# Dilated attention stage: projections of one head pair interleaved on TensorE with the attention of the pair before, k and v held twice, one-block units

## The chip, the cores and the metric

One core of a Trainium2 chip runs the whole program in one launch. The metric is the device time of one execution in microseconds. The kernel before takes 4474.52 us (median of 3 runs, 4471.94 to 4477.66).

TensorE (PE) multiplies into PSUM, VectorE (DVE) and ScalarE (ACT) move data out of PSUM and do the elementwise work, GpSimd (POOL) and the sync engine (SP) issue DMAs here. Each engine runs its own instruction list in order and the engines meet at semaphores.

## The reference, cut to what matters

The program is one step of a hybrid decoder layer over 2048 prompt tokens and 32 sample tokens. The stage that changes computes, for 3 groups of 8 heads of size 64 with (window, dilation) of (128, 1), (512, 4) and (2048, 16), the projections q, k, v = xn @ W_in and then sliding attention with a linear bias:

```python
def _dilated_prompt(q, k, v, window, dil, slopes):
    ...   # tokens regrouped by stride into blocks of 128, each with the block before it
    valid = (delta >= 0) & (delta <= nk) & ~(first & (c < A_BLOCK))
    bias = -slopes[:, None, None] * (dil * delta).astype(jnp.float32)
    s = jnp.einsum('nbqhd,nbkhd->nbhqk', qb, kk).astype(jnp.float32) * A_SCALE + bias
    s = jnp.where(valid[None, :, None], s, -jnp.inf)
    lse = jax.nn.logsumexp(s, axis=-1)
    p = jnp.exp(s - lse[..., None]).astype(v.dtype)
    o = jnp.einsum('nbhqk,nbkhd->nbqhd', p, vv)
    ...
```

The last k and v rows of each group (128, 512 and 2048 tokens) are outputs too (`win0/1/2_prompt`), and so are the sample windows `win0/1/2_sample`: copies of the state tensors moved up by 4 rows, 64 MB for group 2 alone.

## The kernel before

The program is a list of stages: norm, latents, `stage_dilated`, gates, latent attention, sample parts, join, project, output. The order on every engine is written out by hand, and each stage ends before the next begins.

`stage_dilated` works on 12 head pairs (two heads of 64 side by side, 128 columns), four per group. All of xn, transposed and split into a high and a low part (`xT`), lies in SBUF. For a pair n the body does, in this order on TensorE:

- v: four projections of 512 tokens (`project(0, k)`), each 8 chunks of 3 matmuls (`split_matmul`, lines 109 to 111), into the four banks of `S`; then the 32 sample tokens (`sample`, 24 small matmuls);
- k: the same, with the v that ScalarE has staged in `qT` turned 128 x 128 at a time (line 714) into `T` and from there into `v`; then sample;
- q: the same, with the last k tiles turned for the window output (line 731), copied to `knat`, which lies in `sm[1]` and, for group 2, in `raw[1]` too;
- attention in 8 units of two blocks: `scores` (line 745), DVE adds bias and takes the row maximum (`mask`, line 648), ACT takes exp (line 592), TensorE turns the weights (`turns`, line 763), ACT and DVE copy them to `pT` (599, 662), TensorE multiplies with v (`values`, line 781), DVE copies the result to one of four buffers `rec` (668, 669) and SP stores it (line 520).

So within a pair the projections come first and the attention second, and the next pair begins when the attention has ended. In groups 0 and 1 most blocks see two blocks of keys (nk = 2); in group 2 every block sees one (nk = 1).

The DMAs of the stage: SP loads the weights (`raw`, line 479, 512 KB each), the bias (488), and stores v (493 to 498; for group 2 it is 1 MB in 2048 rows of 512 bytes), k (507), sample rows (515) and the records (520, 66 KB per block, 128 rows of 528 bytes). All of these go through one hardware queue. POOL issues the copies of the sample windows (`move`, line 542), through the software queue: for pairs 0 to 7 one copy of 4088 KB when the first v projection of the pair is done and one when the first k projection is done; for pairs 8 to 11 two copies (group 1: 4064 KB, group 0: 992 KB) when the first v projection is done. Each DMA adds 16 to its semaphore when it has landed.

`mask` waits, before it writes row maxima to a `rec` buffer, until that buffer's last record is stored (`rec_stored`), and in unit 1 until the k rows that lie in `sm[1]` are stored (`kn_stored`).

Of the kernel before, what the change touches and what calls it, by code (L numbers as in the profile page):

```python
# [26 lines left out]
F32 = mybir.dt.float32  # L27
F32R = mybir.dt.float32r
I32 = mybir.dt.int32
ALU = mybir.AluOpType  # L30
# [4 lines left out]
P = 128  # L35
# [357 lines left out]
def stage_dilated(nc, t, xT, xs, ident, copied):  # L393

    with ExitStack() as ctx:
        m = Mem(nc, ctx, "dil")
        raw = [m.sb(f"raw{b}", [P, KC, P]) for b in range(2)]
        w = [[m.sb(f"w{b}_{h}", [P, KC, P], F32R) for h in ("hi", "lo")] for b in range(2)]
        qT = m.sb("qT", [P, SEQ])
        kT = m.sb("kT", [P, SEQ])
        v = m.sb("v", [P, NT, VW])
        sm = [m.sb(f"sm{b}", [P, 2, 2, 2 * P]) for b in range(2)]
        pT = [m.sb(f"pT{b}", [P, 4, P]) for b in range(2)]  # L410
        neg = [m.sb(f"neg{b}", [P, 2, 2]) for b in range(2)]
# [3 lines left out]
        S = m.ps("S", [P, 4, 512])  # L415
        T = m.ps("T", [P, 2, 4, P])
        O = m.ps("O", [P, 2, 2, 256])

        raw_in = [m.sem(f"raw_in{b}") for b in range(2)]
        bias_in, ones_set = m.sem("bias_in"), m.sem("ones_set")  # L420
        w_hi, w_lo = m.sem("w_hi"), m.sem("w_lo")
        q_ready, k_ready, vT_ready, v_ready, hs_ready = (
            m.sem(n) for n in ("q_ready", "k_ready", "vT_ready", "v_ready", "hs_ready"))
        q_out, k_out, vT_out, v_out, hs_out = (m.sem(n) for n in ("q_out", "k_out", "vT_out", "v_out", "hs_out"))
        kn_ready, kn_out = m.sem("kn_ready"), m.sem("kn_out")
        kn_stored = [m.sem("kn_stored_sm"), m.sem("kn_stored_raw")]
        v_stored, hs_stored = m.sem("v_stored"), m.sem("hs_stored")
        s_ready, masked, negated, exped = (m.sem(n) for n in ("s_ready", "masked", "negated", "exped"))
        t_ready, t_out_a, t_out_b = m.sem("t_ready"), m.sem("t_out_a"), m.sem("t_out_b")
        pv_ready, rec_out = m.sem("pv_ready"), m.sem("rec_out")  # L430
        rec_stored = [m.sem(f"rec_stored{b}") for b in range(4)]
        sp_ticks, dve_ticks = m.sem("sp_ticks"), m.sem("dve_ticks")
        NU = NT // 2
        KN_TILES = [min(w_, SEQ) // P for w_, _ in GROUPS]
        KN = [-(-n // 4) for n in KN_TILES]
        KN_BASE = [sum(4 * KN[h] for h in range(g)) for g in range(NG)]


        ORDER = ((2, 0), (1, 1), (0, 0))

        def each_pair(eng, body):

            body(0, 0, 0, False)
            for g in range(NG):
                with eng.Fori(0 if g else 1, 3 if g == NG - 1 else 4) as hp:
                    body(g, hp, hp + 4 * g, False)
            body(NG - 1, 3, 4 * NG - 1, True)

        def knat(k):

            if k < 2:
                return sm[1][:, k, :, :].rearrange("p h c -> p (h c)").rearrange("p (s c) -> p s c", c=P)
            return raw[1][:, 4 * (k - 2):4 * (k - 1), :]

        def kn_stores(g, hp, place):

            here = [min(2, KN[h]) if place == 0 else max(0, KN[h] - 2) for h in range(NG)]
            return hp * here[g] + 4 * sum(here[:g]) + here[g]

        def blocks(g, u):  # L460

            nb = NT // GROUPS[g][1]
            return [(s, 2 * u + s, 2 * u + s - ((2 * u + s) % nb > 0), 1 + ((2 * u + s) % nb > 0)) for s in range(2)]
# [8 lines left out]
        with nc.Block() as block:  # L472
            @block.sync
            def _(sp):
                def load(n, o):

                    which, b = ORDER[o]
                    src = t["w_in"][:, ds(n * P + which * QKV, P)]
                    sp.dma_start(raw[b][:, :, :], src.rearrange("(c p) n -> p c n", p=P)).then_inc(raw_in[b], 16)

                load(0, 0)
                load(0, 1)

                def body(g, hp, n, last):
                    held(sp, w_lo, n * 3 + 1, sp_ticks)
                    load(n, 2)
                    held(sp, masked, n * NU, sp_ticks)
# [1830 lines left out]
```

## Time and profile before

| | before |
|---|---|
| time, median of 3 runs | 4474.52 us |
| span of the profiled execution (its own time is given as this span alone) | 4485.9 us |
| `stage_dilated` in it | 201.8 to 1612.9 us, 1411.1 us |
| of these, pairs 0 to 7 (groups 0 and 1) | 907.0 us |
| of these, pairs 8 to 11 (group 2) | 504.1 us |
| TensorE busy over the span | 3613.9 us, 81% |

The span is 11.4 us over the median of the runs. In the rows below, "busy" of a matmul is from its start to a modelled end, and matmuls overlap; the distance between two starts is what one costs when they follow each other. PEclk is the granted clock of TensorE, 1.0 being 2.4 GHz and 0.5 being 1.2 GHz. Times in windows are counted from the start of the span.

### The profile page before, as it was taken

What the parts mean: (1) busy time and instruction counts of PE and PEld (TensorE: products, weight loads), DVE (VectorE), ACT (ScalarE), POOL (GpSimd) and SP (SyncE); (2) the same over time, 40 slices, a digit from 0 to 9 for tenths busy, and PEclk for the clock granted to TensorE, in tenths of its full rate; (3) what the DMA queues carried; (4) which work ended last, traced back from release to release, by engine and by line L of the source; (5) the groups of instructions that cost most, each with busy time, mean ns of one, the idle gap of its engine ahead of it and who ended that gap; (6) DMA issues with size and microseconds to landing.
All of it is one profiled execution on the core that took longest, in us unless ns stands there. A gap on an engine that the chain in (4) does not pass through costs nothing. (4 is left out here: it accounts for less than half of the span.)

```text
span 4485.9 us, 57605 instructions
## 1 busy us (share of the span) xinstructions
PE 3613.9 (81%) x19368; PEld 3042.1 (68%) x19368; DVE 1323.0 (29%) x3598; ACT 943.0 (21%) x1830; POOL 366.5 (8%) x470
## 2 busy tenths in 40 slices
PE   4899999999888979999899999972444478517989
PEld 3777777787777868888766777751444477416967
DVE  4122222222211121000055555541212122384333
ACT  4322222222211221111134444430000111001021
POOL 0000000000000000000000000002222333102300
PEclk7899999999888879999999999995555556558999
DMA  3233223332222221212110000015553222365534
GB/s 103 96 102 102 95 93 116 106 96 89 80 87 83 75 71 57 71 57 69 70 20 11 12 12 12 12 32 177 190 189 101 68 54 60 122 228 183 182 118 124
DMA packets 312510, 406.73 MB, mean 91 GB/s; under 512 B 74665, under 2 KB 272010, under 8 KB 307034
## 3 DMA queue, kind: packets, MB, share of 16 engines
q1 hardware_dynamic: 278154, 249.11, 18.4%
q0 software_dynamic: 24976, 151.29, 9.6%
q10 hardware_dynamic: 9216, 4.20, 0.3%
q8 instruction: 96, 1.57, 0.2%
q14 instruction: 68, 0.56, 0.0%
HBM read 317.28 MB, written 175.28 MB: 110 GB/s over the span
## 5 line engine op out<-in xcount | busy, mean ns | idle before, releaser
L109 PE MATMUL dil_S<-all_xT_hi,dil_w_hi 128*128 128x512 f32 x1152 | 465.6, 404 | 17.9 <-DVE dil_w_lo L621 17.9
L111 PE MATMUL dil_S<-all_xT_hi,dil_w_lo 128*128 128x512 f32 x1152 | 456.8, 397 | 0.0
L110 PE MATMUL dil_S<-all_xT_lo,dil_w_hi 128*128 128x512 f32 x1152 | 456.4, 396 | 0.0
L109 PE MATMUL gate_ps<-all_xT_hi,gate_w_hi 128*128 128x512 f32 x768 | 306.6, 399 | 10.3 <-DVE gate_w_lo L891 10.3
L111 PE MATMUL gate_ps<-all_xT_hi,gate_w_lo 128*128 128x512 f32 x768 | 305.0, 397 | 0.0
L110 PE MATMUL gate_ps<-all_xT_lo,gate_w_hi 128*128 128x512 f32 x768 | 304.0, 396 | 0.0
L1173 PE MATMUL mla_S<-mla_k,mla_q 96*128 96x512 f32 (+3 forms) x640 | 285.6, 564 | 15.0 <-ACT mla_p L1060 8.4
L1201 PE MATMUL mla_O<-mla_v,mla_pT 128*128 128x66 f32 x2176 | 265.2, 271 | 2.6 <-DVE mla_pT L1120 1.7
L109 PEld LDWEIGHTS dil_S<-all_xT_hi,dil_w_hi 128*128 128x128 f32 x1152 | 222.3, 193 | 62.1 <-DVE dil_w_lo L621 18.0
L1201 PEld LDWEIGHTS mla_O<-mla_v,mla_pT 128*128 128x128 f32 x2176 | 258.7, 192 | 5.0 <-DVE mla_pT L1120 2.6
L111 PEld LDWEIGHTS dil_S<-all_xT_hi,dil_w_lo 128*128 128x128 f32 x1152 | 221.0, 192 | 48.4
L110 PEld LDWEIGHTS dil_S<-all_xT_lo,dil_w_hi 128*128 128x128 f32 x1152 | 221.9, 193 | 44.2
L1402 PE MATMUL sdil_tS<-late_ident,sdil_st 128*32 128x128 f32 x24 | 6.6, 412 | 264.4 <-DVE sdil_st L1323 264.4
L1109 DVE TENSOR_REDUCE mla_stat<-mla_S 128x1 f32<-128x1024 f32 (+2 forms) x192 | 175.4, 913 | 101.7 <-PE mla_S L1173 97.3
L1308 POOL TENSOR_TENSOR sdil_prod<-sdil_qb,sdil_kv 128x1536 f32<-128x1536 f32 x32 | 108.4, 3419 | 1105.6 <-DMA sdil_kv<-in_state_win 1105.6
L592 ACT ACTIVATE dil_sm<-dil_sm,dil_neg 128x256 f32<-128x256 f32 (+1 forms) x384 | 145.7, 450 | 235.2 <-DVE dil_neg L654 234.9
L648 DVE CUSTOM_DVE_ANT_0 dil_sm<-dil_S,dil_bias 128x256 f32<-128x256 f32 (+1 forms) x384 | 117.7, 363 | 253.2 <-PE dil_S L745 177.7
L781 PE MATMUL dil_O<-dil_v,dil_pT 128*128 128x66 f32 x1200 | 183.3, 315 | 9.7 <-ACT dil_pT L599 9.7
L1060 ACT ACTIVATE mla_p<-mla_S,mla_stat 128x1024 f32<-128x1024 f32 (+2 forms) x192 | 166.2, 866 | 108.6 <-DVE mla_stat L1111 108.6
L781 PEld LDWEIGHTS dil_O<-dil_v,dil_pT 128*128 128x128 f32 x1200 | 180.4, 235 | 11.4 <-ACT dil_pT L599 11.4
L763 PE MATMUL dil_T<-all_ident,dil_sm 128*128 128x128 f32 x600 | 101.5, 315 | 104.6 <-ACT dil_pT L599 96.8
L1402 PEld LDWEIGHTS sdil_tS<-late_ident,sdil_st 128*32 128x32 f32 x24 | 2.2, 122 | 265.6 <-DVE sdil_st L1323 265.1
(276 smaller groups left out, 6325.8 us busy)
## 6 DMA issues: line engine op xcount, KB each, us to landing
out_win_sample<-in_state_win POOLq DMA_DIRECT2D x16, 4088.0 KB, 15.0
sdil_kv<-in_state_win SPq DMA_DIRECT2D x72, 512.0 KB
scr_gates<-gate_out POOLq DMA_DIRECT2D x24, 1040.0 KB, 4.5
sdil_qb<-scr_hs SPq DMA_DIRECT2D x32, 768.0 KB
dil_raw<-in_w_in SPq DMA_DIRECT2D x36, 512.0 KB, 4.2
proj_gm<-scr_gates SPq DMA_DIRECT2D x40, 416.0 KB, 3.3
out_win_sample<-in_state_win POOLq DMA_DIRECT2D x4, 4064.0 KB, 2.3
scr_oa<-dil_rec SPq DMA_DIRECT2D x192, 66.0 KB, 1.6
```

Source lines behind the costliest of these rows:

```text
L109: pe.matmul(out, w[0], x[0], start=first, stop=False)
L110: pe.matmul(out, w[0], x[1], start=False, stop=False)
L111: return pe.matmul(out, w[1], x[0], start=False, stop=last)
L592: last = act.activation(part, part, ACT.Exp, bias=neg[b][:, s, h:h + 1])
L648: last = dve.tensor_tensor_reduce(sm[b][:, s, h, 0:nk * P], S[:, 2 * b + h, s * 2 * P:(s * 2 + nk) * P], bias[:, h, (2 - nk) * P:2 * P], 1 ...
L763: last = pe.transpose(T[:, s, h * nk + k, :], sm[u % 2][:, s, h, k * P:(k + 1) * P], ident[:, :])
L781: last = pe.matmul(O[:, u % 2, s, h * 66:(h + 1) * 66], pT[s][:, h * nk + k, :], v[:, j0 + k, h * 66:(h + 1) * 66], start=(k == 0), stop=( ...
L1060: act.activation(p[u % 2][:, 0:nk * P], s2[:, 0:nk * P], ACT.Exp, bias=stat[u % 2][:, 1:2], scale=B_SCALE).then_inc(exped, 1)
L1109: dve.tensor_reduce(stat[b2][:, 0:1], s2[:, 0:nk * P], AX.X, ALU.max).then_inc(maxed, 1)
L1173: last = pe.matmul(S[:, 2 * (u % 2) + a // 4, 0:width], q96[0:NOPE + ROPE, i * P:(i + 1) * P], k96[0:NOPE + ROPE, (j + a) * P:(j + a) * P ...
L1201: last = pe.matmul(O[:, u % 2, 0:VB], pT[u % 2][k // 4][:, k % 4, :], v[:, j + k, :], start=k == 0, stop=k == nk - 1)
L1308: pool.tensor_tensor(prod[tk % 2][:, :, :], qb[f][:, tk, :, :], kv[f][:, tk, :, 0, :], ALU.mult).then_inc(prod_ready, 1)
```

## The change

The work of a pair is cut into 24 ticks. In superstep s (0 to 12) tick t does on TensorE: half of one projection of pair s (12 matmuls; v in ticks 0 to 7, k in 8 to 15, q in 16 to 23, with the sample matmuls behind ticks 7, 15 and 23), then, for pair s - 1, `turns` of block t - 2, `scores` of block t, and `values` of block t - 3. The v tiles are turned in ticks 9 and 10, the k tiles from tick 18 on. The attention thus lies in ticks 0 to 18 of the superstep behind its projections, and superstep 12 has attention alone.

For this k and v are held twice (`kT[2]`, `v[2]`), v is staged in the new pair's `kT`, the projections go to two banks `J`, the scores to two banks `S` (one per head, so one block at a time), units are of one block, and `rec` is four buffers of one block where it was four of two. `raw` is one buffer where it was two; `knat` lies in `sm[0]` and `sm[1]`. All loops are written out, so the instruction lists hold every tick. POOL's code is the same but for the second v buffer: it still waits for the first v projection of a pair, and for the first k projection.

The core of the diff (SP, DVE and TensorE by tick; ACT and `empty_turned` follow the same ticks):

```diff
-        rec = [m.sb(f"rec{b}", [P, 2, REC]) for b in range(4)]
+        RING = 4
+        rec = [m.sb(f"rec{b}", [P, REC]) for b in range(RING)]
...
+        TICKS = 24
+        TURN_LAG, VALUE_LAG = 2, 3
+        V_TICK, KN_TICK = 9, 18
+        KEY_TICKS = (11, 12, 14, 16)
...
+                def load(i):
+
+                    n, o = i // 3, i % 3
+                    col = ORDER[o] * QKV + n * P
+                    waits(sp, w_lo, i)
+                    sp.dma_start(raw[:, :, :], t["w_in"][:, col:col + P].rearrange("(c p) n -> p c n", p=P))\
+                        .then_inc(raw_in, 16)
...
+                def tick_of(s, tick):
+                    o, k, half = tick // 8, tick // 2 % 4, tick % 2
+                    if s < PAIRS:
+                        if k == 1 and half == 1 and s * 3 + o + 2 < PAIRS * 3:
+                            load(s * 3 + o + 2)
+                        if tick == V_TICK + 3:
+                            store_v(s)
+                        if 0 <= tick - KN_TICK - 1 < KN[group(s)]:
+                            store_k(s, tick - KN_TICK - 1)
+                    if s > 0 and 0 <= tick - VALUE_LAG - 1 < NU:
+                        store_record(s - 1, tick - VALUE_LAG - 1)
+                    if tick == 20 and 0 < s < PAIRS:
+                        load_bias(s)
...
+                def mask(n, u):
+
+                    c, nk = n * NU + u, block(n, u)[1]
+                    dve.wait_ge(s_ready, c + 1)
+                    if u == 0:
+                        dve.wait_ge(bias_in, n * 16 + 16)
+                        for place in range(2):
+                            waits(dve, kn_stored[place], 16 * kn_before(n + 1, place))
+                    if u >= 2:
+                        dve.wait_ge(t_ready, SLOT["p", n, u - 2] + 1)
+                    waits(dve, rec_stored[c % RING], c // RING * 16)
...
+                def scores(n, u):
+
+                    g, c = group(n), n * NU + u
+                    j0, nk = block(n, u)
+                    if u == 0:
+                        pe.wait_ge(q_out, n * 4 + 4)
+                        pe.wait_ge(k_out, n * 4 + 4)
+                    waits(pe, masked, c)
...
+                def tick_of(s, tick):
+                    o, k, half = tick // 8, tick // 2 % 4, tick % 2
+                    if s < PAIRS:
+                        project(s, o, k, half)
+                    if s > 0 and 0 <= tick - TURN_LAG < NU:
+                        turns(s - 1, tick - TURN_LAG)
+                    if s > 0 and tick < NU:
+                        scores(s - 1, tick)
+                    if s < PAIRS and V_TICK <= tick < V_TICK + 2:
+                        for j in range(2):
+                            turn_values(s, 2 * (tick - V_TICK) + j)
+                    if s > 0 and 0 <= tick - VALUE_LAG < NU:
+                        values(s - 1, tick - VALUE_LAG)
```

ACT takes the high part of the next weights (`high`) in ticks 1, 9 and 17 behind that tick's exp, DVE the low part (`low`) behind that tick's `record`. In group 1 and group 2 `store_v` and `store_k` write the same rows as before.

## Rows read from the trace of the kernel before

**Rows 1.** Busy by stretch: length, PE, PEld, DVE, ACT, POOL, PEclk, DMA, GB/s.
```profile
201.80:1108.80 907.00, 864.92 (x4957) 722.64 (x4957) 223.81 (x831) 218.07 (x450) 8.13 (x16) 0.96 0.32 103
1108.80:1612.90 504.10, 424.75 (x2210) 362.70 (x2209) 95.77 (x428) 91.56 (x222) 4.91 (x8) 0.81 0.23 80
502.10:542.90 40.80, 33.45 (x275) 29.55 (x275) 23.24 (x96) 20.07 (x44) 0.00 (x0) 0.95 0.08 23
1182.30:1233.90 51.60, 32.22 (x189) 29.16 (x188) 17.85 (x97) 15.56 (x44) 0.00 (x0) 0.58 0.25 77
```

**Rows 2.** Timeline of TensorE, pair 2: start, length, line, tile. Sample, projection, v turned.
```profile
453.31 0.39 PE L111 MATMUL dil_S<-all_xT_hi,dil_w_lo 128*128 128x512 f32 x1
453.53 0.22 PE L109 MATMUL dil_O<-dil_w_hi,all_xs_hi 128*32 128x128 f32 x1
...
454.98 0.44 PE L109 MATMUL dil_S<-all_xT_hi,dil_w_hi 128*128 128x512 f32 x1
...
460.52 0.60 PE L714 MATMUL dil_T<-all_ident,dil_qT 128*128 128x128 f32 x4
460.87 0.48 PE L109 MATMUL dil_S<-all_xT_hi,dil_w_hi 128*128 128x512 f32 x1
461.19 0.39 PE L110 MATMUL dil_S<-all_xT_lo,dil_w_hi 128*128 128x512 f32 x1
```

**Rows 3.** Timeline of TensorE, attention of pair 2, units 0 to 2 (nk = 2).
```profile
509.79 1.06 PE L763 MATMUL dil_T<-all_ident,dil_sm 128*128 128x128 f32 x8 [0.41 <-ACT dil_pT L599]
510.69 1.45 PE L781 MATMUL dil_O<-dil_v,dil_pT 128*128 128x66 f32 x12
512.07 1.13 PE L745 MATMUL dil_S<-dil_kT,dil_qT 64*128 64x256 f32 x8
513.70 1.06 PE L763 MATMUL dil_T<-all_ident,dil_sm 128*128 128x128 f32 x8 [0.49 <-ACT dil_pT L599]
```

**Rows 4.** Timeline of TensorE, attention of pair 8 (nk = 1), around its stall.
```profile
1206.11 1.09 PE L763 MATMUL dil_T<-all_ident,dil_sm 128*128 128x128 f32 x4 [16.84 <-ACT dil_pT L599]
1206.98 1.81 PE L781 MATMUL dil_O<-dil_v,dil_pT 128*128 128x66 f32 x8
1208.73 1.24 PE L745 MATMUL dil_S<-dil_kT,dil_qT 64*128 64x128 f32 x8
```

**Rows 5.** What VectorE's mask (line 648) waited for over the span.
```profile
  DMA out_win_prompt<-dil_sm: 71.4, 4
```

**Rows 6.** Timeline of POOL: the window copies of pairs 2 and 8.
```profile
438.11 0.50 POOL L542 DMA_DIRECT2D out_win_sample<-in_state_win  x1 [88.87 <-PE dil_S L111]
1116.99 1.34 POOL L542 DMA_DIRECT2D out_win_sample<-in_state_win  x2 [89.36 <-PE dil_S L111]
```

**Rows 7.** DMA in stretches 438:446, 1118:1198, 1164:1196: queues; issues to landing.
```profile
out_win_sample<-in_state_win POOLq DMA_DIRECT2D x1, 4088.0 KB, 14.6
...
out_win_sample<-in_state_win POOLq DMA_DIRECT2D x1, 992.0 KB, 79.8
out_win_prompt<-dil_v SPq DMA_DIRECT2D x1, 1024.0 KB, 41.5
...
q0 software_dynamic: 26, 1.69, 12.2%
q1 hardware_dynamic: 26, 0.01, 0.1%
```

**Rows 8.** Timeline of SP's DMA issues, pair 8; then a record store of pair 2.
```profile
1158.56 0.59 SPq L498 DMA_DIRECT2D out_win_prompt<-dil_v  x1
1159.51 36.16 SPq L479 DMA_DIRECT2D dil_raw<-in_w_in  x1
...
513.58 0.89 SPq L520 DMA_DIRECT2D scr_oa<-dil_rec  x2
```

**Rows 9.** Records and weights: DMA issue to landing (min/median/max; pair 2's median).
```profile
DMA to landing us min/median/max: 1.6/1.6/3.5
...
dil_raw<-in_w_in SPq DMA_DIRECT2D x3, 512.0 KB, 3.9
```

More of the change, by code:

```diff
@@ L439, in stage_dilated @@
[L439 to L463, printed above, removed]
+        def group(n):
+            return n // 4
+        def turn_slots():
+            at, count = {}, 0
+            for s in range(PAIRS + 1):
+                for tick in range(TICKS):
+                    if s > 0 and 0 <= tick - TURN_LAG < NU:
+                        at["p", s - 1, tick - TURN_LAG] = count
+                        count += 1
+                    if s < PAIRS and V_TICK <= tick < V_TICK + 2:
+                        for j in range(2):
+                            at["v", s, 2 * (tick - V_TICK) + j] = count
+                            count += 1
+                    if s < PAIRS and 0 <= tick - KN_TICK < KN[group(s)]:
+                        at["k", s, tick - KN_TICK] = count
+                        count += 1
+            return at
@@ L465, in tokens, with kn_before, block @@
+        SLOT = turn_slots()
+        def kn_before(n, place):
+            return sum((KN[group(p)] + 1 - place) // 2 for p in range(n))
+        def block(n, u):
+            nb = NT // GROUPS[group(n)][1]
+            nk = 1 + (u % nb > 0)
+            return u - (nk - 1), nk
         def tokens(g, j, count=1):
@@ L470, in tokens, with each_tick @@
             return slice(start, start + d * (count * P - 1) + 1, d)
-        with nc.Block() as block:
-            @block.sync
-            def _(sp):
[L475 to L487, printed above, removed]
-                    sp.dma_start(bias[:, :, :], t["alibi"][g, :, ds(hp * 2, 2), :]).then_inc(bias_in, 16)
-                    held(sp, v_out, (n + 1) * 4, sp_ticks)
-                    win = t[f"win{g}_prompt"][0]
-                    col = ds(hp * P, P)
+        def each_tick(tick_of, start=None, finish=None):
+            for s in range(PAIRS + 1):
+                if start:
+                    start(s)
+                for tick in range(TICKS):
+                    tick_of(s, tick)
+            if finish:
+                finish()
@@ L500, in body @@
-                    if not last:
-                        held(sp, w_lo, n * 3 + 3, sp_ticks)
-                        load(n + 1, 0)
-                    for k in range(KN[g]):
-                        tiles = min(4, KN_TILES[g])
-                        held(sp, kn_out, KN_BASE[g] + hp * KN[g] + k + 1, sp_ticks)
-                        rows = slice(k * 4 * P, (k * 4 + tiles) * P)
-                        sp.dma_start(win[rows, 0, col].rearrange("(s p) c -> p s c", p=P), knat(k)[:, 0:tiles, :])\
-                            .then_inc(kn_stored[k // 2], 16)
@@ new lines, in turns @@
+                def turns(n, u):
+                    i, c, nk = SLOT["p", n, u], n * NU + u, block(n, u)[1]
+                    pe.wait_ge(exped, c + 1)
+                    waits(pe, t_out[i % 2], i // 2)
+                    for h in range(2):
+                        for k in range(nk):
+                            last = pe.transpose(T[:, i % 2, h * nk + k, :], sm[u % 2][:, h, k * P:(k + 1) * P],
+                                                ident[:, :])
+                    last.then_inc(t_ready, 1)
@@ L808, in stage_gates @@
+                each_tick(tick_of)
 def stage_gates(nc, t, xT, xs):
```

513 lines of the change are left out of this document (249 added, 264 removed).

## The prediction

> **What bounds the kernel now.** I read the page first: TensorE is busy 81% of the span, and the dilated stage is 1411 us of it. The windows split the stage at the first projection of each pair: eight pairs of groups 0 and 1 take 907.0 us, 113.4 each, and the four of group 2 take 504.1 us, 126.0 each, though their attention has about half the matmuls, since every block sees one block of keys [rows 1]. Within pair 2 the projections are a solid block and the attention is 40.8 us; in pair 8 the attention is 51.6 us at a mean clock of 0.58 [rows 1]. So TensorE bounds the projections at full clock, and the attention is bounded by TensorE's own short matmuls with small gaps for the chain scores, mask, exp, turns, copy, values. In units 1 to 2 of pair 2 turns begin every 3.91 us (509.79 to 513.70), with gaps of 0.4 to 0.5 us [rows 3].
>
> The third thing is a transfer. In each pair of group 2 the mask stood still for a DMA, 71.4 us in four waits [rows 5]; in pair 8 TensorE lost 16.84 us by it, and then went on at half clock (eight values matmuls from 1206.98 to 1208.73, 0.22 us each, where twelve took 1.38 us, 0.115 each, at full clock) [rows 3, 4]. That wait starts with POOL's window copies: issued at 1116.99, they landed 79.8 us later [rows 6, 7]. From 1164 to 1196 the two queues moved 26 packets each, 1.69 MB against 0.01 MB: that is 65 KB packets of the copy and 512-byte packets of SP's queue, one against one. 26 in 32 us is one in 1.2 us, or one in 2.4 us on each of two DMA engines, if it is two. The bulk of the copy sits on few engines, and whatever SP has sent to them gets one small packet through per large one. The v store of 1 MB, issued at 1158.56, needed 41.5 us to land, the weight load behind it was not even taken for 36.16 us, and the k stores that the mask waits for came after that [rows 7, 8]. In the kernel before only this store meets the copy, because all other stores of a pair lie in its attention, when POOL is silent. This is what the change must be read against.
>
> **The change, part by part.** Sums are made in the profiled execution (span 4485.9 us, 11.4 over the median); I add the difference to the median.
>
> *TensorE's work per superstep, if nothing waits.* A projection matmul costs 0.227 us (453.31 to 453.53 is one step, and so the 288 of a pair are 65.4 us). A sample projection is 453.53 to 454.98, 1.5 us, three of them 4.5. Four v tiles turned cost 0.35 (460.52 to 460.87) and 0.09 over the normal step on the way back (460.87 to 461.19 against 0.227): 0.44, four times 1.8 [rows 2]. Of the attention, eight turns cost 0.90 (509.79 to 510.69), twelve values 1.38, so 16 cost 1.84, and eight scores, ending 1.13 us after their first start, some 0.85 [rows 3]: 3.6 us for two blocks, 1.8 for one, 28 us for 16 blocks in group 0. A block with nk = 1 has half the turns and values and scores between half and all of 0.43: 0.23 + 0.46 + 0.4 = 1.08, so 17.4 for a pair of group 2 and 26 for one of group 1 (12 blocks of one kind, 4 of the other). What the trace doesn't show is a switch from projections to 64-row scores and back four times a tick. Nearest is the 0.09 of the turned tiles; I take 0.2 a tick, 3 us a superstep, and for the range 0 to 8 us. Hand-overs at ticks 8 and 16, where the next projection needs the bank just being emptied (a copy by ACT behind that tick's exp), and the two `T` buffers in ticks 9 and 10, I put at 2 us. That gives 105 us with group 0's attention, 103 with group 1's, and 96 with group 2's (its k tiles cost 1.8 more). DVE and ACT are no bound: DVE was busy 23.2 us and ACT 20.1 in those 40.8 us [rows 1], and now they have 75 us for it. Against 113.4 and 126.0 this is the gain that the change aims at, 8 to 10 us on the first pairs and 23 to 30 on the last, where it would also remove the half clock. S being one buffer and the chain being three ticks long costs nothing, since a tick has 2.72 us of projection (12 x 0.227) in it.
>
> *The DMAs, moved.* Record stores used to be issued with POOL silent. Now the stores of pair s - 1 lie in ticks 4 to 19 of superstep s, and POOL's copies still start with the first v projection of pair s (end of tick 1) and the first k projection (end of tick 9). `mask` of block u waits for the record of block u - 4, stored one tick before: DVE ends record 0 some 0.8 us after tick 3, the issue and 1.6 us of landing [rows 8, 9] bring it to 2.8 us, and the mask is due 4 us after that tick (2.72 of projection, turns, scores). So undisturbed there is about 1.2 us to spare; with a copy under way there is none. Behind the waiting mask stand on DVE the `pT` copies and records, and TensorE's `scores` of the next tick waits for `masked`, with the projections behind it in the same list. A DMA stall therefore stops the projections too.
>
> *Supersteps 1 to 7.* Ticks 0 to 3 are short of turns and values: they end at about 3.6, 6.8, 10.4 and 15.1 us, then 4.7 us each. The first v projection is done at 6.3. The copy starts some 4 us later and needs 14.6 us from issue to landing [rows 7], so it ends at about 24. Load 3s + 2 is issued at about 11.5 (an estimate: block 1's scores end at 6.8, then mask, exp, high part and low part in turn, about 1.2 us each), inside the copy, and record 0 at about 16, behind it in the same queue; both land at 26 to 27. Scores of block 5, due at 23, then start at 27.8: 5 us lost. The second copy comes at ticks 9 to 12 and catches record 6 or 7 in the same way: 6 us (the mask is due 4 us behind the tick's start, the copy lasts 13 to 14). With 2 us for a lower clock after each gap taken together, 13 us per superstep. The bounds are 0 and 16.
>
> *Supersteps 8 to 11.* The copy of groups 1 and 0 starts as early, and in pair 8 its last piece landed 83 us after the first v projection (about 1114.3, pair 8 having begun at 1108.8) [rows 1, 6, 7], so it ends at 6.3 + 83 = 89. The load issued at 11.5 has 1024 rows of 512 bytes, 64 for each of 16 engines, and on the slow ones 32 at most pass in that time, so record 0 behind it lands at about 91, the mask of block 4 is done at 92, and scores of block 5, due at 22.5, start then: 70 us lost, and 2.5 us for a clock that has fallen (as after the 17 us stall of [rows 4]). If the load gets ahead of the copy, only the records are slow, eight packets on each engine at 2.4 us, 19 us a record: block 7's mask is the last to be held and tick 8's scores start at 91 instead of 37: 54 us. I take 70, as the issue falls behind the start of the copy by a microsecond or two. The old stall of 17 us and the half clock of group 2 go, and what comes late next is this. The v store at tick 12 and the k stores then find free engines.
>
> *The ends.* Superstep 0 has no attention: 65.4 + 4.5 + 1.8 and small waits, 73 us. Superstep 12 has attention alone with nothing to cover the chain, 18 ticks of about 2 us (values at half clock as in [rows 4], DVE's mask, copies and record about 1.8 us a block): 38 us.
>
> *The sum.* 73 + 4 x (105 + 13) + 3 x (103 + 13) + (103 + 72.5) + 3 x (96 + 72.5) + 38 = 73 + 472 + 348 + 175.5 + 505.5 + 38 = 1612 us, against 1411.1 before: 201 us more. With the hand-overs rounded down a little I forecast 4474.5 + 196 = 4670 us. Everything else (the unrolled instruction lists, POOL's two more sets of memset, the smaller `raw`) I put at nothing: no idle time of TensorE in these rows has such a cause, and a late load has the slack of five ticks when no copy is running; if fetching did show, it would be gaps of TensorE with no releaser.
>
> **A rule weighed.** The rows show one small packet per large one between queues [rows 7]. The Trainium skill, "DMA: Bandwidth & Descriptors", section "Queues, rings and completion order", says that an engine goes round its queues and drains a whole packet, typically 9 to 17 descriptors, before it switches. By that rule SP's eight rows per engine and record would pass in one turn, and the stalls would nearly vanish (rival 1). The 26 against 26 speak against it here. "Perfetto Trace Analysis", section "Optimization Strategy", says that regimes with different limits may gain by being interleaved; that is the 9 to 30 us per pair above, and it leaves out that the second regime's stores come into the first one's transfers.
>
> **Rivals.** (1) Small packets pass in groups of eight or more per turn: then a record costs 2.4 us more instead of 19, the load lands by 28 us, and a superstep loses about 6 us in each kind. 73 + 4 x 111 + 3 x 109 + 110 + 3 x 104 + 38 = 1304: 107 us less, 4368 us, faster. It decides where a record lands within about 4 us of its tick's end. Against it stand the equal packet counts. (2) No collision at all, because record stores spread over engines that the copies leave free: 73 + 4 x 105 + 3 x 103 + 103 + 3 x 96 + 38 = 1231, 180 us less, 4295 us. Against it: the v store was sent to all engines and most of it did not land for 36 us. The same time would come if the stores slipped between the copies. (3) The collision only in group 2, where the large packets sit on two engines for 80 us, and not in supersteps 1 to 7, where each engine has a few: 4670 - 91 = 4579 us; in the range. (4) Worse: the forecast and besides a switching cost of 0.6 us a tick or records that land in 3.5 us (the longest seen [rows 9]) in most ticks, which costs up to 0.8 us a tick: 11 x 16 x 0.6 = 106 us, 4776 us. (5) The change doesn't do what it says, the attention not overlapping since each engine's list blocks at once: then it would be one-block units in series, in effect (4) again.
>
> **How the numbers follow.** The forecast with its milder forms (rival 3, or 54 in place of 70 us, 4 x 16 = 64 less) has a chance of 0.76, rival 1 has 0.08, rival 2 has 0.05, rival 4 with 5 has 0.09, and 0.02 is for no change by a mixture. The range takes in the bounds: down 64 for the records alone and 76 of the 91 of supersteps 1 to 7 gives 4530; up 11 x 5 = 55 for switching and 25 for longer copies gives 4750. Faster by over 0.2%, which is about what a measurement of this kernel can tell from no change, 0.13; within it 0.02; slower 0.85.
>
> **What would show it.** In the profile after: mask (in DVE) waiting for a DMA of `dil_rec`, about 70 us once in each of supersteps 8 to 11 and 5 to 8 us twice in each of 1 to 7; ACT's high part waiting for `dil_raw` in the same places; supersteps of 116 to 118 and then 168 to 175 us; TensorE at full clock in what is left, with starts of projection matmuls 0.227 us apart and ticks of 4.7 us. Wrong would be: record stores landing in 2 to 4 us during a copy (rival 1 or 2), ticks over 5.3 us with no DMA in sight (rival 4), or the copies themselves getting longer or starting later than 4 us after the first v projection.

## The result and the profile after

| | before | after | ratio |
|---|---|---|---|
| time, median | 4473.23 us (4 runs, 4468.07 to 4477.66) | 4693.66 us (4 runs, 4693.02 to 4694.23) | 1.0495, 95% interval 1.0481 to 1.0508 |
| span of the profiled execution | 4485.9 us | 4691.5 us | |
| dilated stage in it | 1411.1 us | 1630.7 us | |

The change makes the kernel 4.95% slower, 220 us by the medians. The dilated stage alone is 219.6 us longer; the other stages together are 3060.8 us in place of 3074.8 us (the profiled execution of before was some 11 us above its median). The forecast was 4670 us.

The page of the kernel after names the wait in its list of costliest groups. The columns are busy time, mean, then idle time of the engine just before the group and what ended it:

```profile
L809 PE MATMUL dil_S<-dil_kT,dil_qT 64*128 64x256 f32 (+1 forms) x768 | 172.1, 531 | 310.0 <-DVE dil_rec L717 309.8
L717 DVE CUSTOM_DVE_ANT_0 dil_sm<-dil_S,dil_bias 128x256 f32<-128x256 f32 (+1 forms) x384 | 125.1, 363 | 832.2 <-DMA scr_oa<-dil_rec 440.9
```

Line 717 is the mask, line 809 the scores. The mask stood 440.9 us for the store of a record; before, it stood 71.4 us for the k store and never for a record [rows 5]. TensorE stood 309.8 us in front of its scores for that mask.

By stretch (length; PE, PEld, DVE, ACT, POOL busy; PEclk; DMA share; GB/s): superstep 2 (attention of group 0), superstep 6 (group 1), superstep 9 (group 2), and the stage. These stand against [rows 1].

```profile
391.30:507.40 116.10, 110.04 (x632) 87.84 (x629) 32.34 (x129) 28.23 (x57) 1.00 (x2) 0.96 0.31 100
860.70:980.80 120.10, 114.75 (x616) 89.40 (x613) 31.58 (x129) 27.14 (x57) 1.00 (x2) 0.97 0.32 100
1281.00:1449.80 168.80, 102.07 (x555) 82.02 (x553) 27.11 (x131) 24.54 (x58) 1.22 (x2) 0.80 0.18 61
201.70:1832.40 1630.70, 1315.97 (x7164) 1044.12 (x7164) 362.21 (x1559) 319.09 (x684) 13.03 (x24) 0.89 0.25 83
```

Superstep 9 has 66.7 us without TensorE work. Its timeline, first TensorE around tick 5, then POOL, SP and DVE. Compare the copy's start with [rows 6], and the place of the old stall with [rows 4]:

```profile
1303.73 0.38 PE L820 MATMUL dil_T<-all_ident,dil_sm 128*128 128x128 f32 x2
1370.77 0.81 PE L809 MATMUL dil_S<-dil_kT,dil_qT 64*128 64x128 f32 x4 [66.66 <-DVE dil_rec L717]
...
1288.45 1.31 POOL L580 DMA_DIRECT2D out_win_sample<-in_state_win  x2 [179.28 <-PE dil_J L111]
...
1281.46 1.26 SPq L558 DMA_DIRECT2D scr_hs<-dil_hs  x3
1292.07 0.40 SPq L495 DMA_DIRECT2D dil_raw<-in_w_in  x1
1297.16 82.54 SPq L538 DMA_DIRECT2D scr_oa<-dil_rec  x4
...
1370.20 0.29 DVE L717 CUSTOM_DVE_ANT_0 dil_sm<-dil_S,dil_bias 128x128 f32<-128x128 f32 x1 [73.07 <-DMA scr_oa<-dil_rec]
```

The superstep began at 1281.0. POOL issued the copies at 7.5 us into it, SP the weight load at 11.1 and the first record at 16.2. The mask of block 4 waited 73.07 us for that record, and TensorE, which had gone on until the scores of block 5, 66.66 us. Over the kernel, records landed after (issue to landing, min/median/max; before as in [rows 9]):

```profile
DMA to landing us min/median/max: 1.6/1.6/74.2
```

The v store, which needed 41.5 us before [rows 7], now comes after the copy has ended and lands quickly:

```profile
out_win_prompt<-dil_v SPq DMA_DIRECT2D x1, 1024.0 KB, 5.5
```

### The profile page after: what moved, and what is told of

Its sections match the earlier page's. It is cut to its first block and busy times, and to the rows that moved or that the text cites. A ratio compares the mean times of both kernels' runs of the same rounds, so it can differ in the third digit from the quotient of the medians.

```text
span 4691.5 us, 56983 instructions
## 1 busy us (share of the span) xinstructions
PE 3587.7 (76%) x19368; PEld 2950.9 (63%) x19368; DVE 1366.1 (29%) x3898; ACT 950.8 (20%) x1842; POOL 366.7 (8%) x474
## 3 DMA queue, kind: packets, MB, share of 16 engines
q8 instruction: 130, 2.13, 0.2%
## 5 line engine op out<-in xcount | busy, mean ns | idle before, releaser
L109 PE MATMUL dil_J<-all_xT_hi,dil_w_hi 128*128 128x512 f32 x1152 | 481.8, 418 | 21.0 <-DVE dil_w_lo L692 17.6
L111 PE MATMUL dil_J<-all_xT_hi,dil_w_lo 128*128 128x512 f32 x1152 | 459.8, 399 | 0.0
L110 PE MATMUL dil_J<-all_xT_lo,dil_w_hi 128*128 128x512 f32 x1152 | 458.5, 398 | 0.0
L809 PE MATMUL dil_S<-dil_kT,dil_qT 64*128 64x256 f32 (+1 forms) x768 | 172.1, 531 | 310.0 <-DVE dil_rec L717 309.8
L717 DVE CUSTOM_DVE_ANT_0 dil_sm<-dil_S,dil_bias 128x256 f32<-128x256 f32 (+1 forms) x384 | 125.1, 363 | 832.2 <-DMA scr_oa<-dil_rec 440.9
L663 ACT ACTIVATE dil_sm<-dil_sm,dil_neg 128x256 f32<-128x256 f32 (+1 forms) x384 | 156.6, 455 | 807.6 <-DVE dil_neg L723 807.6
L809 PEld LDWEIGHTS dil_S<-dil_kT,dil_qT 64*128 64x128 f32 x768 | 88.2, 270 | 350.3 <-DVE dil_rec L717 318.9
L109 PEld LDWEIGHTS dil_J<-all_xT_hi,dil_w_hi 128*128 128x128 f32 x1152 | 223.4, 194 | 74.0 <-DVE dil_w_lo L692 17.7
L111 PEld LDWEIGHTS dil_J<-all_xT_hi,dil_w_lo 128*128 128x128 f32 x1152 | 221.5, 192 | 50.8
L110 PEld LDWEIGHTS dil_J<-all_xT_lo,dil_w_hi 128*128 128x128 f32 x1152 | 223.0, 194 | 40.4
L836 PEld LDWEIGHTS dil_O<-dil_v,dil_pT 128*128 128x128 f32 x1200 | 162.8, 206 | 50.3 <-issue 49.5
```

What stands on the lines that cost most here:

```text
L109: pe.matmul(out, w[0], x[0], start=first, stop=False)
L110: pe.matmul(out, w[0], x[1], start=False, stop=False)
L111: return pe.matmul(out, w[1], x[0], start=False, stop=last)
L663: last = act.activation(part, part, ACT.Exp, bias=neg[u % 2][:, h:h + 1])
L717: last = dve.tensor_tensor_reduce(sm[u % 2][:, h, 0:nk * P], S[:, h, 0:nk * P], bias[:, h, (2 - nk) * P:2 * P], 1.0, LOWEST, ALU.add, ALU. ...
L809: last = pe.matmul(S[:, h, 0:nk * P], qT[r, tokens(g, u)], kT[n % 2][r, tokens(g, j0, nk)], start=True, stop=True)
```

## The experiments

The theory to be tested has three parts. DMA engines take packets of different queues in turn, one for one. The copies for pairs 8 to 11 put 65 KB packets on two engines for 80 us. The new order puts record stores and weight loads beside them, and the four-deep ring of records carries the delay to DVE and from there to TensorE. Times of the experiments are medians; the ratio is to the kernel before, run on the same chip, with its 95% interval. e2, e3 and e4 were run twice, e7 nine times, the others four times.

| run | what is different | time, us | ratio (interval) |
|---|---|---|---|
| after | | 4693.66 | 1.0495 (1.0481 to 1.0508) |
| e1_spread | after, copies of groups 1 and 0 one row at a time | 4440.06 | 0.9925 (0.9900 to 0.9950) |
| e2_thin | after, those copies in small packets, still two engines | 4553.42 | 1.0178 (1.0145 to 1.0211) |
| e3_nocopies | after, no window copies | 4357.13 | 0.9739 (0.9707 to 0.9771) |
| e4_before_nocopies | before, no window copies | 4391.89 | 0.9817 (0.9784 to 0.9850) |
| e5_ring8 | after, eight record buffers | 4550.11 | 1.0169 (1.0144 to 1.0194) |
| e6_spread_ring8 | after, e1 and e5 together | 4353.35 | 0.9723 (0.9704 to 0.9743) |
| e7_late | after, copies in a later stage | 4498.60 | 1.0052 (1.0038 to 1.0066) |
| e8_before_late | before, copies in a later stage | 4524.02 | 1.0109 (1.0087 to 1.0131) |
| e9_before_spread | before, copies as in e1 | 4386.72 | 0.9806 (0.9787 to 0.9825) |
| e10_load_other_queue | after, q's weight load in ScalarE's queue | 4653.21 | 1.0402 (1.0382 to 1.0422) |
| e11_contiguous_scores | e6, scores read columns side by side | 4300.37 | 0.9612 (0.9593 to 0.9631) |

**Spreading the copy (e1).** The copy of group 1 covers two sample rows per DMA, and its outermost size of 2 put it on two engines. One row per DMA lets it use 16 (its packets then take 85% of the time of 16 engines from 1225 to 1243).

```diff
-                    move(1, i * 2, 2, slice(0, kept[1]))
-                    move(0, i * 2, 2, slice(0, kept[0]))
+                    for half in range(2):
+                        move(1, i * 2 + half, 1, slice(0, kept[1]))
+                        move(0, i * 2 + half, 1, slice(0, kept[0]))
```

> The changed kernel with the window copies of groups 1 and 0 issued for one sample row at a time (four DMAs a pair, each able to use all or half of the 16 engines) where it was two rows at a time (two engines each). My theory: the 64 to 68 us stall at tick 5 of supersteps 8 to 11 comes from small packets waiting behind 65 KB packets on the two engines of the copy; spread over 16 engines the copy ends after about 15 us and leaves a stall like that of supersteps 1 to 7, 1.5 to 8 us. So about 240 us less than the changed kernel: 4455 us (4435 to 4475). Rival, the stall is due to one-block records and the four-deep ring alone: no change, 4690 us.

Measured 4440.06 us, 254 us less than after. Superstep 9:

```profile
1217.10:1324.50 107.40, 102.45 (x555) 82.24 (x553) 27.12 (x131) 24.57 (x58) 1.97 (x4) 0.97 0.32 96
```

168.8 us became 107.4. The same bytes at the same moment, on more engines, cost 5 us of TensorE gap in place of 67. The rival (the ring and the one-block records alone) is out: nothing in the ring was changed. That the ring has a part in it e5 shows. That edit alone makes the changed kernel 0.75% faster than the kernel before.

**Small packets on the same two engines (e2).** Does it matter that the copy sits on two engines, or that its packets are large? Here k and v are copied by DMAs of their own, so that no long run can be formed.

```diff
-                    pool.dma_start(t[f"win{g}_sample"][ds(b, count), rows].rearrange("b i c n -> b i (c n)"),
-                                   old.rearrange("b i c n -> b i (c n)")).then_inc(copied, 16)
+                    new = t[f"win{g}_sample"][ds(b, count), rows]
+                    for c in range(2):
+                        pool.dma_start(new[:, :, c, :], old[:, :, c, :]).then_inc(copied, 16)
```

> The changed kernel with the same copies of groups 1 and 0 still two rows at a time, on two engines, but k and v columns as DMAs of their own, so that the packets are 2 KB and not 65 KB. My theory (queues take turns packet by packet, so a small packet waits for one packet of the other queue): the copy still lasts some 80 to 95 us, but a record of 8 packets per engine then loses under 1 us, the stall falls from 67 us to under 5, and the time is 4435 us (4415 to 4465). Rival, bytes or bandwidth of the copy on its two engines or in HBM hold SP's queue, whatever the packets: stall of 60 us or more stays, 4690 us.

Measured 4553.42 us: neither 4435 nor 4690, and outside the expected range. The gap at tick 5 fell from 67 us to 5.9 to 8.5, where under 5 was expected, and others came later in the superstep. A stretch of 12 us late in superstep 8, when the v store was under way:

```profile
DMA packets 394, 0.68 MB, mean 56 GB/s; under 512 B 14, under 2 KB 260, under 8 KB 394
...
q0 software_dynamic: 134, 0.55, 11.1%
q1 hardware_dynamic: 260, 0.13, 3.6%
...
scr_oa<-dil_rec SPq DMA_DIRECT2D x1, 66.0 KB, 14.8
```

The copy moves 134 packets of 4 KB (0.55 MB / 134), 67 per engine, one in 0.18 us; the 260 of SP's queue are a record's on all 16 engines and, for most of the time, one of the v store for each one of the copy. So the turn-taking held, and its price per small packet went with the size of the large one: 0.18 us in place of 2.4. My sum had counted the record's 8 packets only. The load's 64 and the v store's 128 per engine stand ahead of records too, and 128 x 0.18 = 23 us is longer than the ring lasts; the record above landed after 14.8 us. The number of engines did not stay at two in every superstep. In stretches of 15 us early in superstep 9 and in superstep 10 the copy took 25.1% and 11.9% of the time of 16 engines, that is four engines and two:

```profile
q0 software_dynamic: 459, 1.52, 25.1%
...
q0 software_dynamic: 179, 0.73, 11.9%
```

Superstep 10, on two engines, is the clean comparison: its gap at tick 5 was 8.5 us against 66.7 with large packets, some 8 times shorter, though each of the two engines moved nearly the same (0.73 MB in 15 us, 24 GB/s; 65 KB in 2.4 us, 27 GB/s). So the theory stands and the bandwidth rival is out. Supersteps 8 and 10, on two engines, took 151.4 and 146.7 us, superstep 9, on four, 122.4.

**No copies (e3 and e4).** The window copies are left out of the changed kernel and of the kernel before; the rows of the sample windows that they fill are not written.

```diff
-                with pool.Fori(0, DB) as b:
-                    pool.wait_ge(vT_ready, b * 4 + 1)
-                    move(2, b, 1, slice(0, kept[2] // 2))
...
```

> The changed kernel with all sample window copies left out (those output rows are not written), to read the change without any copy beside it. My theory: no wait of the mask for a record over 1 us anywhere; supersteps 1 to 4 of 109 us, 5 to 7 of 115, 8 of 115, 9 to 11 of 100; 4693 less 4 x 67, less 7 x 6, less 5 for the clock: 4380 us. My prediction's floor of 105, 103 and 96 us would give 4310 us. Rival, copies are not the cause: 4690 us.

> The kernel before with all sample window copies left out. My theory: its only collision is the v store of group 2, so four stalls of 17 us go and the half clock behind them in part: 4 x 17 to 4 x 25, so 4475 - 70 to 4475 - 100: 4390 us. Its difference to the changed kernel without copies is what interleaving alone is worth: by my prediction's terms 4390 - 4310 = 80 us, by the superstep lengths read from the profile after about 10 us. Rival: interleaving alone is a loss, that is this one faster than the changed kernel without copies by more than 10 us.

Measured 4357.13 and 4391.89 us. Without copies the changed kernel is 35 us faster than the old one. e4 came out as expected (4390); e3 is 23 us under the 4380 expected, its supersteps being up to 3 us shorter than expected. Supersteps 1, 5 and 9 of e3:

```profile
275.10:381.30 106.20, 106.08 (x631) 85.05 (x628) 32.33 (x130) 29.45 (x57) 0.00 (x0) 1.00 0.11 30
700.70:813.70 113.00, 112.43 (x615) 87.57 (x613) 31.26 (x130) 27.41 (x56) 0.00 (x0) 1.00 0.11 32
1154.20:1253.90 99.70, 99.62 (x555) 80.17 (x553) 27.23 (x131) 24.55 (x58) 0.00 (x0) 1.00 0.19 52
```

TensorE is busy all of the time at full clock. This is the floor of the new order: 106.2, 113.0 and 99.7 us. 337 us of the changed kernel's time (4693.66 - 4357.13) hang on copies that take no TensorE time; in the kernel before it is 81 us (4473.23 - 4391.89).

**A deeper ring (e5), and both repairs (e6).**

```diff
-        RING = 4
+        RING = 8
```

> The changed kernel with eight record buffers where it has four; the copies stay as they are. My theory: the mask of block u then waits for the record of block u - 8. The copies of supersteps 1 to 7 last 13 us, three ticks, and are covered: superstep lengths fall to those without copies, 106 and 113 us (4 x 9.6 + 3 x 6.8 = 59 us less). In supersteps 8 to 11 the stall starts at tick 9 and not at tick 5, so about 48 us in place of 67 (72 less in all). 4693 - 131 = 4562 us (4545 to 4585). Rival, the weight load behind the copy holds ScalarE and so the stall even earlier, or the ring is not what the mask waits for: 4650 us or more.

> Both repairs: copies of groups 1 and 0 one sample row at a time, and eight record buffers. My theory: every copy now ends within 17 us and the ring covers it, so the time is that of the changed kernel without any copy, 4357 us, or up to 10 us over it: 4362 us. Rival, the copies cost TensorE time in other ways too (loads, v and k stores, shared engines): more than 20 us over 4357, that is 4380 us or more.

Measured 4550.11 us and 4353.35 us. With eight buffers the gaps in supersteps 1 to 7 are gone, and in 8 to 11 the stall begins at tick 9 and is 40.9, 48.6, 48.8 and 49.0 us long (48 expected). Eight buffers of one block are as many blocks as the four buffers of two in the kernel before: the change had itself halved the ring. With both, supersteps 2, 6 and 9 with all copies running are as long as without any:

```profile
381.50:487.80 106.30, 106.18 (x631) 85.05 (x628) 32.63 (x129) 28.23 (x57) 1.00 (x2) 1.00 0.34 109
813.80:926.90 113.10, 112.53 (x617) 87.69 (x614) 31.92 (x129) 27.14 (x57) 1.00 (x2) 1.00 0.33 106
1154.30:1254.10 99.80, 99.72 (x557) 80.25 (x554) 27.21 (x131) 24.55 (x58) 1.97 (x4) 1.00 0.34 104
```

The rival that copies cost TensorE time by other ways is out. e6 computes everything and beats both kernels: 2.8% under the kernel before, 7.3% under the changed one (4353.35 / 4693.66).

**The copies in another stage (e7 and e8).** POOL issues them in the latent attention, one every eight units.

```diff
+                for n in range(3 * DB):
+                    pool.wait_ge(exped, n * step + 1)
+                    b, part = n // 3, n % 3
+                    if part < 2:
+                        move(2, b, slice(part * (kept[2] // 2), (part + 1) * (kept[2] // 2)))
+                    else:
+                        move(1, b, slice(0, kept[1]))
+                        move(0, b, slice(0, kept[0]))
```

> The changed kernel with all window copies taken out of the dilated stage and issued by GpSimd in the latent attention stage, one every eight units (32 copies, each over 8 or 16 engines), where TensorE works and the DMA queues carry 12 GB/s. Records stay four deep. My theory: the dilated stage as without copies, and the later stage covers them with its six record buffers of 3.9 us units: 4357 to 4370 us, 4363 expected. Rival, the collision moves along with the copies and is paid there: 4400 us or more.

> The kernel before with its window copies moved in the same way. My theory: the time of the kernel before without copies, 4392 us, plus up to 10: 4397 us, so that the difference to the changed kernel with late copies, 34 us or 0.8%, is what interleaving is worth once the DMAs are out of the way. Rival: moving the copies costs here as well, 4420 us or more.

Measured 4498.60 and 4524.02 us: both expectations missed, the rivals hold. The dilated stage of e7 has the lengths of e3. The collision moved along: in the latent attention of e7 DVE waits for the stores of that stage's records, in e3 it has no such wait. The columns are waiter, awaited, us in total, times, longest, from 2130 to 2900 us.

```profile
DVE mla_S L1160 <- DMA scr_ob<-mla_rec: 53.1, 8, 8.0
DVE mla_stat L1162 <- DMA scr_ob<-mla_rec: 23.3, 5, 6.7
```

The stage from its first matmul to its last, in e7 and then in e3 (length; PE, PEld, DVE, ACT, POOL busy; PEclk; DMA share; GB/s):

```profile
2135.70:3024.00 888.30, 804.22 (x4384) 590.00 (x4384) 429.27 (x1143) 316.43 (x473) 15.93 (x32) 0.90 0.34 108
2135.30:2882.30 747.00, 726.70 (x4384) 538.80 (x4384) 428.85 (x1143) 316.58 (x473) 0.00 (x0) 0.99 0.06 12
```

So the whole of the 141 us (4498.60 - 4357.13) lies in this stage. DVE's waits are not a part of it that can be subtracted, since TensorE goes on during some of them. TensorE's own waits for what ACT and DVE hand it (`mla_p`, `mla_pT`) rose from 11 to 70 us, and its mean granted clock fell from 0.99 to 0.90. How much each cost by itself is not shown. A stage whose queues look idle is no free place for large packets, if its own records are stored through a short ring.

**The kernel before with the copy spread (e9).** The same edit as e1 in the old kernel.

> The kernel before with the copies of groups 1 and 0 issued one sample row at a time, over 16 or 8 engines in place of two. My theory: the copy has ended long before the v store of its pair is issued, the four stalls of 17 us and their half clock go, as when the copies are left out: 4392 us, 4385 to 4405. The difference to the changed kernel with both repairs (4353) is then what interleaving brings when the DMAs are in order: 35 to 50 us. Rival, that stall was the k store's own: 4473 us as before.

Measured 4386.72 us, 1.9% under the kernel before. Pair 8 of e9 against 125 us in [rows 1]:

```profile
1105.10:1208.20 103.10, 98.34 (x555) 83.54 (x554) 24.53 (x107) 22.77 (x56) 1.97 (x4) 0.95 0.33 100
```

So the stall of [rows 4] was the copy's too, and interleaving with both repairs brings 4386.72 - 4353.35 = 33 us, 0.8% (35 to 50 expected). Both kernels then have the same copies and room for eight blocks of records.

**The weight load in another queue (e10).** ScalarE issues q's weight load behind the exp of tick 3; SP no longer does.

```diff
+                    if s < PAIRS and tick == 3:
+                        i = s * 3 + 2
+                        col = ORDER[2] * QKV + s * P
+                        act.wait_ge(w_lo, i)
+                        act.dma_start(raw[:, :, :], t["w_in"][:, col:col + P].rearrange("(c p) n -> p c n", p=P))\
+                            .then_inc(raw_in, 16)
```

> The changed kernel with the weight load of q (load 3s + 2, issued by SP before tick 4) issued by ScalarE behind the exp of tick 3, so in another queue than the records; copies and ring as they are. My theory: within one queue of one DMA engine packets go in order, so in the changed kernel the record of block 0 stands behind 64 packets of the load; without them each record needs 8 turns of 2.4 us, 19 us, on the slow engines, and masks 4 to 7 pass one by one during the copy: the loss in supersteps 8 to 11 is 54 us and not 65 to 68: 4693 - 4 x 13 = 4641 us (4625 to 4655), and the record's landing times show steps of 19 us. Rival, the copy holds everything until it ends: 4690 us, one stall of 65 us.

Measured 4653.21 us. DVE's waits in superstep 9, which began at 1265.1:

```profile
1305.19 0.29 DVE L723 CUSTOM_DVE_ANT_0 dil_sm<-dil_S,dil_bias 128x128 f32<-128x128 f32 x1 [23.91 <-DMA scr_oa<-dil_rec]
1332.09 0.29 DVE L723 CUSTOM_DVE_ANT_0 dil_sm<-dil_S,dil_bias 128x128 f32<-128x128 f32 x1 [25.60 <-DMA scr_oa<-dil_rec]
1354.40 0.29 DVE L723 CUSTOM_DVE_ANT_0 dil_sm<-dil_S,dil_bias 128x128 f32<-128x128 f32 x1 [21.33 <-DMA scr_oa<-dil_rec]
```

(Line 723 is the mask in this kernel.) One stall of 67 us became three of 16 to 21 us in TensorE (55.0 us together in this superstep, 49.1 to 55.0 in the four), 54 expected. Block by block a record gets through while the copy runs; eight turns of 2.4 us and the 1.6 us of an undisturbed landing are 20.8 us, and the mask waited 21.3 to 25.6. The rival (all held until the copy's end) is out, and it shows that in the changed kernel the load ahead of the record, in the same queue, made the stall one long piece.

**Scores without stride (e11).** e6 with q and k read side by side in all groups, so that the scores of groups 1 and 2 are of other tokens.

```diff
-                        last = pe.matmul(S[:, h, 0:nk * P], qT[r, tokens(g, u)], kT[n % 2][r, tokens(g, j0, nk)],
+                        last = pe.matmul(S[:, h, 0:nk * P], qT[r, u * P:(u + 1) * P], kT[n % 2][r, j0 * P:(j0 + nk) * P],
```

> The changed kernel with both repairs, and scores that read q and k columns side by side in all groups instead of with a stride of 4 or 16 tokens (wrong scores in groups 1 and 2; the same number and size of matmuls). My theory: the strided read is why four scores take 1.21 us in group 1 against 0.63 in group 0; then supersteps 5 to 8 fall from 113 to 106 us, and 9 to 11 by some 4 us (0.73 to 0.5 us a block): 4 x 7 + 3 x 4 + 3 in the tail = 43 less than 4353: 4310 us. Rival, group 1 is longer for another reason: 4353 us.

Measured 4300.37 us, 53 us under e6. A tick of group 1 in the kernel after, then one in e11; the step to the next start is the cost of four scores. The last line of each is their weight loads (PEld):

```profile
795.58 0.38 PE L820 MATMUL dil_T<-all_ident,dil_sm 128*128 128x128 f32 x2
795.88 1.28 PE L809 MATMUL dil_S<-dil_kT,dil_qT 64*128 64x256 f32 x4
797.10 1.23 PE L786 MATMUL dil_T<-all_ident,dil_kT 128*128 128x128 f32 x8
...
795.88 0.55 PEld L809 LDWEIGHTS dil_S<-dil_kT,dil_qT 64*128 64x128 f32 x4 [0.17 <-issue]
```

```profile
764.93 0.70 PE L810 MATMUL dil_S<-dil_kT,dil_qT 64*128 64x256 f32 x4
765.56 1.11 PE L837 MATMUL dil_O<-dil_v,dil_pT 128*128 128x66 f32 x8
...
764.93 0.30 PEld L810 LDWEIGHTS dil_S<-dil_kT,dil_qT 64*128 64x128 f32 x4 [0.17 <-issue]
```

1.22 us against 0.63. The edit takes the stride out of both operands of the scores, q, which is loaded as weights, and k, which is streamed, so it doesn't show which of the two costs the time; the weight loads alone fell from 0.55 to 0.30 us. Superstep 6 fell from 113.1 us in e6 to 104.8 and superstep 9 from 99.8 to 95.0; 43 us less were expected and 53 measured:

```profile
804.70:909.50 104.80, 104.23 (x615) 83.68 (x613) 31.50 (x129) 27.16 (x57) 1.00 (x2) 1.00 0.36 114
1120.40:1215.40 95.00, 94.91 (x557) 76.77 (x554) 27.16 (x131) 24.57 (x58) 1.98 (x4) 1.00 0.36 109
```

## Why the prediction was right, and where its terms were off

The forecast named the direction, the place and the price: 196 us more, measured 220. Term by term, in the profiled execution (starts of supersteps read from the first projection matmul of each, that of superstep 12 from its first scores):

| term | forecast, us | measured, us |
|---|---|---|
| superstep 0 | 73 | 73.9 |
| supersteps 1 to 4 | 118 each | 115.8, 116.0, 117.1, 116.4 |
| supersteps 5 to 7 | 116 each | 119.8, 120.1, 119.5 |
| superstep 8 | 175.5 | 180.7 |
| supersteps 9 to 11 | 168.5 each | 168.9, 168.1, 170 |
| superstep 12 | 38 | 44 |
| sum | 1612 | 1630.7 |
| floor without copies, attention of group 0 / 1 / 2 | 105 / 103 / 96 | 106.2 / 113.0 / 99.7 (e3) |
| lost to copies (less e3), supersteps 1 to 7 | 13 | 9.6 to 10.8 (group 0), 6.5 to 7.1 (group 1) |
| TensorE's stall, supersteps 8 to 11 | 70 | 64.3, 66.7, 66.7, 67.9 |

In part the sum is that close by luck. In supersteps 5 to 7 the floor was 10 us too low and the loss to copies 6 us too high, and much the same holds for superstep 8, so that the errors cancel in part.

*The collision.* Right in each step: the copy starting before the load, the record behind the load, the mask of block 4 and the scores of block 5 as the place, and the end of the copy as the moment of release. The bound of 54 us for records alone was met by e10. The old stall did go, and the v store found free engines (5.5 us).

*Supersteps 1 to 7.* The mechanism held, the size was too high. At tick 5 TensorE lost 1.2 to 1.5 us where I had 5, and in group 1 nothing. The copy came earlier than I had it: in superstep 2 it was issued 7.1 us into the superstep (398.42) and landed after 15.0 us, where my sum let it start at about 10 and end at 24, and so record 0 had landed at 24.1, where I had 26 to 27. At tick 11 it lost 4.4 to 5.2 us (group 1: 4.1 to 4.8) where I had 6. The rest came as a fallen clock. In superstep 1 TensorE stood still from 333.4 to 337.9 and then ran at 1.2 GHz (steps of 0.43 us between projection matmuls, where 0.227 is the full clock) until 345.6:

```profile
337.86 1.23 PE L809 MATMUL dil_S<-dil_kT,dil_qT 64*128 64x256 f32 x4 [4.46 <-DVE dil_rec L717]
...
344.72 0.63 PE L109 MATMUL dil_J<-all_xT_hi,dil_w_hi 128*128 128x512 f32 x1
345.15 0.63 PE L110 MATMUL dil_J<-all_xT_lo,dil_w_hi 128*128 128x512 f32 x1
345.58 0.53 PE L111 MATMUL dil_J<-all_xT_hi,dil_w_lo 128*128 128x512 f32 x1
```

That clock cost about 3.9 us (9.6 less 1.2 and 4.5), where I had 2.

*The floor of group 1, the term that was mis-sized.* I took the price of scores from a unit of group 0 and used it for group 1. Reading q and k with a stride of 4 tokens costs twice as much for the same matmuls, 1.22 us against 0.63 per block. So 103 us should have been 113. e11 shows it: 104.8 us without the stride. The kernel before pays it as well, and its trace had it in the scores of pairs 4 to 7, which my sum left out. Eight scores of pair 5 take 2.13 us from start to start, where I had 0.85 for eight:

```profile
852.24 2.19 PE L745 MATMUL dil_S<-dil_kT,dil_qT 64*128 64x256 f32 x8
854.37 0.88 PE L763 MATMUL dil_T<-all_ident,dil_sm 128*128 128x128 f32 x6
```

In group 2 the same cause takes 4.8 us (99.8 in e6, 95.0 in e11), which is all of 99.7 against 96.

*The gain.* Interleaving alone is worth far less than the 180 us of rival 2. That sum left out what the old order itself lost to the copies, 81 us (e4), and its floor was too low: 1231 us for the stage, where e3 has about 1297. Two experiments measure the gain: 35 us with no copies (e4 less e3) and 33 us with spread ones (e9 less e6). Per pair it is 6.4 us in group 0 (112.7 to 106.3), nothing in group 1 (112 to 113), 3.3 in group 2 (103.1 to 99.8). What interleaving can fill is TensorE's idle time, and in e9 that was 7.3 us in a pair of group 0 (112.7 less 105.4 busy) and 3.3 in one of group 1 (112.2 less 108.9); why group 1 kept nothing of it is not shown. The 23 to 30 us a pair that I gave the change in group 2 were mostly the copy's stall and the clock behind it, and a small edit of the old kernel brings them (e9).

*The tail.* 44 us where I had 38. Its blocks run at a mean clock of about 0.6, with nothing beside the chain; what the 6 us are is not shown.

*Rivals.* Rival 1 (groups of small packets per turn) would have given landing times near 4 us; e10's waits of 21 to 26 us and e2's packet counts are against it. "DMA: Bandwidth & Descriptors" of the Trainium skill, section "Queues, rings and completion order", says that a DMA engine drains a whole packet, typically 9 to 17 descriptors, from one queue before it switches. These traces differ: 26 rows of 512 bytes passed beside 26 pieces of 65 KB [rows 7], one for one. Rival 2 (no collision) fell with the 440.9 us. Rival 3 (group 2 only) fell: supersteps 1 to 7 lose 6.5 to 10.8 us. Rival 4's switching cost is small: the floor of group 0 was 1.2 us over the estimate. Its price of 4776 us lay above the upper bound of 4750, and the sums of rival 1 for supersteps 8 to 11 are 7 us too high for 6 us a superstep; neither changed the forecast. Rival 5 (no overlap) fell with the profile of e3, where TensorE is busy all of superstep 1 with both kinds of work in it.

## What to carry to other kernels

Before stores or loads are moved beside other work, look up which transfers of other queues run at that moment, how large their packets are and on how many engines they lie; one large packet per small one is the rate to reckon with, and a store's own length says nothing. A ring of buffers must last for the longest such transfer, not for the median landing time; here doubling a ring of 528-byte rows and letting a copy spread over all engines turned a loss of 5% into a gain of 2.8%. When a stage looks as if it would gain from another order of work, repair its transfers first and measure again: of the 180 us that the new order promised here without copies in its way, 81 were the old order's own loss to the copies, and 33 to 35 were what it brought.

## What the runs showed of the hardware that I had not expected

- TensorE's matmul price depends on how its operands lie in SBUF: four scores of 64 x 256 take 0.63 us with the columns of both operands side by side and 1.22 us with a stride of 4 tokens in both (e11).
- A DMA whose outermost size is 2 used two engines for its data, 80 us for 4 MB (12.2% of 16 engines' time in [rows 7], that is two); one with a single row of the same data used 16, and the 5 MB of a pair were through in 17 us (e1, from the packets' times).
- Splitting a copy by columns gave 4 KB packets and a cost of 0.18 us per small packet passed, against 2.4 us with 65 KB packets. The delay goes with the size of the other queue's packet.
- Moving the copies, 88 MB, into a stage that used 12 GB/s cost 141 us there (e7 less e3), 132 us in the kernel before (e8 less e4).
